# Eight-kilobyte rows for an expert's gate and up weights, paid for with a strided weight load in the token gather

## The chip, the cores and the metric

The kernel runs on one core of one Trainium2 chip. The core has five engines that run side by side: TensorE (PE, matrix products; its weight loads are listed apart as PEld), VectorE (DVE), ScalarE (ACT), GpSimd (POOL) and SyncE (SP), which here only issues transfers. Sixteen DMA engines move data between the chip's memory and the core's on-chip memory. The metric is the device time of one execution in microseconds; lower is better.

## The reference, cut to what matters

One layer over 256 tokens of width 2048: a projection, two mixers (a gated recurrence and a convolution), an output projection with a layer norm, and then a mixture of experts. The experts are what the change touches. There are 32 (4 groups of 8); a router gives each token two experts of one group and two weights.

```
h = silu(x @ w_gate[e]) * (x @ w_up[e])        # x: 2048 wide, h: 512 wide
y = y + (h * weight[token, e]) @ w_down[e]     # back to 2048
out = layer_norm(alpha * x + y)
```

All is float32. Gate, up and down of one expert are 4 MiB each, so the 32 experts hold 384 MiB, and every expert's weights are read.

## The kernel before, in words

**Stages.** Up to about 440 us the kernel runs the projections and mixers, with weights split into two float32r parts. Then it normalises, routes, and goes through the experts two at a time: 16 pairs. An expert takes 64 token slots. An expert with more than 64 tokens gets a further "item" after the pairs, one expert at a time; in this data one item runs. A last layer norm and the store follow.

**Weights.** SP loads expert weights into `ring`, 8 slots of 2 MiB. A gate/up piece is one slot: 512 of the 2048 input rows (a quarter `q`) of gate and of up, one DMA of 1 MiB each (`load_gu`, L370). A down piece is half of the down matrix, two DMAs of 1 MiB (L392). A pair is 8 gate/up pieces and 4 down pieces, so 16 MiB and 8 MiB. Before it loads a slot anew, SP waits until PE has used the slot's old piece (`await_piece`, L395). PE in turn waits on `arrived` before it uses a piece.

The views at L315 and L316 say which row goes to which partition. With `(q k p)`, partition `p` of quarter `q` holds rows 512q + p, 512q + 128 + p, 512q + 256 + p and 512q + 384 + p: four runs of 2 KB (512 floats), far apart in memory. The down view at L317, `(h c p) d`, gives each partition one run of 8 KB (2048 floats) in each DMA.

**Tokens.** `rows` holds the normalised tokens, token by partition, two tiles `t` of 128 tokens. PE gathers a pair's tokens by a product with a one-hot matrix `pick` (`gather`, L1415 to L1430), which also turns them: the stationary operand is 128 columns of `rows`, the moving operand is `pick[:, t, :]` (128 tokens by 128 slots), and the result has input rows on partitions and slots along the row. A quarter is 4 blocks `k` times 2 tiles, 8 products; the four quarters of a pair are 32 products. ACT copies each quarter from PSUM to `xg` (`take_quarter`), and `gate_up` (L1453) uses `xg[:, kk, cols]` against ring row block `k` with kk = 4q + k. So block `k` of a ring piece and block `kk` of `xg` have to hold the same rows, partition by partition; their order among the blocks does not matter to the sum.

**Order on PE in a pair.** Eight gate/up pieces, each followed by one product that scatters a part of the pair before; then gather quarter 0 of the next pair, a transpose of the hidden values, gather quarter 1, the first down piece with gather quarters 2 and 3 in and behind it, a transpose, and the second down piece. All products go through the helper at L1261. A float32 product shows as two MATMUL and two LDWEIGHTS records, so a quarter of the gather is 16 records of each, and a pair has 64.

Names: L370 gate and up DMAs, L392 down DMAs; `psum<-turned,rows` is the gather, `psum<-ring,turned` gate and up, `psum<-ring,scaling` down, `psum<-scaling,turned` the scatter.

Of the kernel before, what the change touches and what calls it, by code (L numbers as in the profile page):

```python
# [26 lines left out]
P = 128  # L27
TT = SEQ // P
# [28 lines left out]
KP = KD // GU_PIECES  # L57
# [33 lines left out]
def build(nc, io, out):  # L91
# [8 lines left out]
    with ctx:  # L100
        def sb(name, shape, dt=f32):
            return ctx.enter_context(nc.sbuf_tensor(name, shape, dt))
# [21 lines left out]
        rows = sb("rows", [P, TT, D])  # L124
# [23 lines left out]
        psum = ctx.enter_context(nc.psum_tensor("psum", [P, 8, 512], f32))  # L148
# [51 lines left out]
        pick = turned[:, 2048:2304].rearrange("p (t s) -> p t s", t=TT)  # L200
# [111 lines left out]
        out_v = out.rearrange("b (t p) d -> (b t) p d", p=P)  # L312
        w_in_v = io["w_in"].rearrange("l (k p) c -> (l p) k c", p=P)
        w_out_v = io["w_out"].rearrange("l (k p) c -> (l p) k c", p=P)
        w_gate_v = io["exp_w_gate"].rearrange("l g e (q k p) f -> (l g e) q p k f", p=P, k=KP)  # L315
        w_up_v = io["exp_w_up"].rearrange("l g e (q k p) f -> (l g e) q p k f", p=P, k=KP)  # L316
        w_down_v = io["exp_w_down"].rearrange("l g e (h c p) d -> (l g e) h c p d", p=P, c=2)  # L317
        gu_slot = [ring[:, s, :].rearrange("p (w k f) -> p w k f", w=2, k=KP) for s in range(RING)]
        down_slot = [ring[:, s, :].rearrange("p (c d) -> p c d", c=2) for s in range(RING)]
# [20 lines left out]
        def split_part(w, j):  # L340

            return w[:, j % 2, :].rearrange("p (k c) -> p k c", k=KD if j < 2 * len(IN_ORDER) else CT)

        def gather_bank(n, q):

            return 4 + q if isinstance(n, int) and n == 0 else 0
# [912 lines left out]
        def _(pe):  # L1259
            def mm(dst, lhs, rhs, first, last):  # L1260
                return nc.tensor.matmul(dst, lhs, rhs, start=first, stop=last)  # L1261
# [92 lines left out]
            for n in range(OUT_CHUNKS):  # L1354
# [14 lines left out]
                for b in range(2):  # L1369
# [6 lines left out]
                    for m, t in ([(m, t) for t in range(TT) for m in range(3)] if by_tile else  # L1376
# [6 lines left out]
                        for k in range(CT):  # L1383
                            ins = mm(psum[:, 2 * (n % 4) + t, 0:CHUNK], part[:, b * CT + k, t * P:(t + 1) * P],
                                     split_part(w, j)[:, k, :], b == 0 and m == 0 and k == 0,
                                     b == 1 and m == 2 and k == CT - 1)
# [8 lines left out]
            for k in range(KD):  # L1395
# [3 lines left out]
                for t in range(TT):  # L1399
                    ins = mm(psum[t * SLOTS:t * SLOTS + n, t, 0:P], router_w[:, k, :], h_t[:, k, t * P:(t + 1) * P], k == 0, k == KD - 1)  # L1400
            ins.then_inc(logits_t, 1)
            pe.wait_ge(logits_copied, 1)
            for t in range(TT):
                at = slice(t * SLOTS, t * SLOTS + n)
                ins = nc.tensor.transpose(psum[:, 2 + t, 0:n], router_t[at, :], ident[at, at])
# [9 lines left out]
            def gather(n, q):  # L1415

                if q == 0:
                    pe.wait_ge(onehot_ready, 2 * n + 1)
                bank = gather_bank(n, q)
                if isinstance(n, int) and n == 0:  # L1420

                    pe.wait_ge(h2_ready, TT)
                else:

                    pe.wait_ge(xg_copied, n * QUARTERS + q)
                for k in range(4):
                    kk = 4 * q + k
                    for t in range(TT):
                        ins = mm(psum[:, bank, k * P:(k + 1) * P], rows[:, t, kk * P:(kk + 1) * P], pick[:, t, :], t == 0, t == TT - 1)
                ins.then_inc(xg_gathered, 1)  # L1430

            def turn_place(n):
# [27 lines left out]
            def body(g, first=False):  # L1460
                for u in range(UNROLL):
# [11 lines left out]
                    if starts:  # L1473
                        gather(0, 0)
                    else:

                        pe.wait_ge(xg_copied, (n + 1) * QUARTERS)
                    for e in range(2):
                        if e == 1:

                            pe.wait_ge(hid_ready, n * 2 + 1)
                        for q in range(GU_PIECES):
                            s = here(e * GU_PIECES + q)
                            if starts and e == 0:

                                pe.wait_ge(xg_copied, q + 1)
                            for k in range(KP):
                                ins = gate_up(s, k, q * KP + k, 1, slice(e * SLOTS, (e + 1) * SLOTS))
                            ins.then_inc(gu_used, 1)
                            if starts and e == 0:  # L1490
                                for later in {0: (1, 2), 1: (3,)}.get(q, ()):
                                    gather(0, later)
                                if q == 2:
                                    turn_place(0)
                            if scatters:
                                r = e * 4 + q
                                if not (isinstance(g, int) and n == 1 and r == 0):

                                    pe.wait_ge(added, (n - 1) * ROUNDS + r)
                                scatter_round(n - 1, r, (u + 1) % 2)  # L1500
                            if e == 1 and q == 1:

                                pe.wait_ge(place_copied, n + 1)
                                turn_hid(n, 0)
                    gather(n + 1, 0)
                    pe.wait_ge(hid_copied, n * 2 + 1)
                    turn_hid(n, 1)
# [118 lines left out]
```

## Time and profile before

| What | us |
|---|---|
| median of 3 runs | 1523.15 |
| lowest and highest run | 1522.89, 1526.76 |
| profiled execution, first to last instruction (the span) | 1518.6 |
| device time around that span (median less span) | 4.6 |
| PE busy in the span | 1323.1 |
| span before the first expert piece on PE | 469.2 |

The profile lists the profiled execution by its span; its own device time is taken as that span and the 4.6 us that the median has around it. A busy PE is not PE at its peak: matmul records overlap and their ends are modelled, so the pace is read from starts, not from busy sums. The DMA share is over 16 engines; it reads 1.04 where they are all busy.

### The profile page before, as it was taken

The page shows a single profiled execution, that of the slowest core. Times are in us where ns is not written, and L with a number is a line of the kernel's source. Part 1 is how long each engine was busy: PE and PEld are TensorE (multiplying, and loading weights), DVE is VectorE, ACT ScalarE, POOL GpSimd, SP SyncE. Part 2 cuts the span into 40 slices and gives each one's busy share as a digit, 9 for nine tenths or more (in the row PEclk, how much of TensorE's full clock was granted, in tenths as well). Part 3 has the DMA queues.
Part 4 walks back from the last instruction along what each step waited for, and adds up shares of the span by engine and source line. Part 5 has one row for each costly group of instructions (what it writes and reads, how often), then busy time and mean ns, then how long its engine had stood idle before and what let it go on. Part 6 is the DMA issues. An engine that isn't in the chain of part 4 may idle for free.

```text
span 1518.6 us, 17651 instructions
## 1 busy us (share of the span) xinstructions
PE 1323.1 (87%) x7140; PEld 716.0 (47%) x7140; DVE 497.6 (33%) x851; ACT 280.5 (18%) x405; POOL 323.5 (21%) x91
## 2 busy tenths in 40 slices
PE   2894657679967999999999999999999999999994
PEld 1894657679964433434334334243342433424331
DVE  4899947993165011111111111111111111110125
ACT  3331223493331101101011011010110101101001
POOL 5583895847870000000000000000000000000002
PEclk7997879889988999999999999999999999999997
DMA  8353325227874999999999999999999999999992
GB/s 248 112 173 105 103 64 167 76 91 262 302 268 173 377 405 389 403 400 391 405 389 403 401 391 405 389 404 401 391 405 389 403 401 391 405 389 403 401 402 107
DMA packets 210515, 477.75 MB, mean 315 GB/s; under 512 B 7207, under 2 KB 56807, under 8 KB 192423
## 3 DMA queue, kind: packets, MB, share of 16 engines
q1 hardware_dynamic: 208944, 471.89, 83.5%
q0 software_dynamic: 960, 5.03, 1.0%
q8 instruction: 32, 0.52, 0.1%
q10 hardware_dynamic: 567, 0.21, 0.1%
q14 instruction: 12, 0.10, 0.0%
HBM read 475.00 MB, written 2.10 MB: 314 GB/s over the span
## 4 chain that ended last, share of the span: by engine, by line
SPq 36%; PE 35%; DVE 17%; DMA 4%; issue 3%; POOL 3%; ACT 2%; DVEq 0%; ACTq 0%
PE psum L1261 35%; SPq L370 32%; DVE scratch L915 8%; SPq L392 4%; POOL w_lo L505 3%; DVE scratch L910 2%; DMA w_raw<-in_w_in 2%; DMA ring<-in_exp_w_down 1%; DMA w_raw<-in_w_out 1%; ACT w_hi L580 1%; DVE scratch L954 1%; DVE scratch L956 1%; DVE scratch L936 0%; DVE act_hi L966 0%; DVE act_lo L868 0%
## 5 line engine op out<-in xcount | busy, mean ns | idle before, releaser
L1261 PE MATMUL psum<-ring,turned 128*64 128x512 f32 x2112 | 481.1, 598 | 20.6 <-DMA ring<-in_exp_w_up 18.4
L505 POOL TENSOR_TENSOR w_lo<-w_raw,w_hi 128x2048 fp32r<-128x2048 f32 x48 | 277.1, 5780 | 132.9 <-ACT w_hi L580 132.8
L1261 PEld LDWEIGHTS psum<-ring,turned 128*64 128x64 f32 x2112 | 142.4, 136 | 333.7 <-issue 276.7
L1151 DVE TENSOR_TENSOR region<-region,psum 128x512 f32<-128x512 f32 x128 | 88.0, 688 | 497.6 <-PE psum L1261 497.6
L1261 PE MATMUL psum<-ring,scaling 128*64 128x512 f32 x1056 | 237.4, 597 | 8.5 <-DMA ring<-in_exp_w_down 8.1
L541 POOL TENSOR_TENSOR region<-region,ring 128x1152 f32<-128x1152 f32 x1 | 3.2, 3204 | 1047.2 <-ACT region L807 1047.2
L1261 PEld LDWEIGHTS psum<-turned,rows 128*128 128x128 f32 x1088 | 129.3, 194 | 48.1 <-issue 35.6
L1261 PE MATMUL psum<-scaling,turned 128*128 128x512 f32 x272 | 150.4, 641 | 0.1
L1261 PE MATMUL psum<-turned,rows 128*128 128x128 f32 x1088 | 139.4, 282 | 8.6 <-ACT turned L741 7.3
L915 DVE SCALAR_TENSOR_TENSOR scratch<-scratch 128x256 f32<-128x256 f32 x256 | 141.2, 630 | 0.0
L1261 PEld LDWEIGHTS psum<-ring,scaling 128*64 128x64 f32 x1056 | 73.4, 137 | 136.8 <-issue 133.4
L580 ACT CAST w_hi<-w_raw 128x2048 fp32r<-128x2048 f32 x48 | 91.1, 1903 | 233.3 <-PE psum L1261 206.1
L1261 PE MATMUL psum<-act_hi,w_lo 128*128 128x256 f32 x512 | 71.6, 296 | 41.2 <-POOL w_lo L505 41.2
L1261 PE MATMUL psum<-act_hi,w_hi 128*128 128x256 f32 x512 | 73.3, 300 | 27.6 <-DVE scratch L924 25.8
L1131 DVE TENSOR_SCALAR turned<-slot_id,rank 128x64 f32<-128x64 f32 (+1 forms) x66 | 12.3, 250 | 246.8 <-PE psum L1435 229.0
L1261 PEld LDWEIGHTS psum<-scaling,turned 128*128 128x128 f32 x272 | 41.2, 188 | 107.2 <-issue 104.7
L1261 PEld LDWEIGHTS psum<-act_hi,w_lo 128*128 128x128 f32 x512 | 68.1, 204 | 42.0 <-POOL w_lo L505 42.0
L741 ACT COPY turned<-psum 128x512 f32<-128x512 f32 x68 | 39.9, 586 | 255.2 <-PE psum L1261 255.2
L751 ACT ACTIVATE turned<-psum 128x256 f32<-128x256 f32 x32 | 12.3, 384 | 392.0 <-PE psum L1261 392.0
L1261 PEld LDWEIGHTS psum<-act_hi,w_hi 128*128 128x128 f32 x512 | 69.6, 208 | 28.9 <-DVE scratch L924 26.4
L1261 PE MATMUL psum<-act_lo,w_hi 128*128 128x256 f32 x512 | 69.0, 289 | 4.0 <-DVE act_lo L868 4.0
L1261 PEld LDWEIGHTS psum<-act_lo,w_hi 128*128 128x128 f32 x512 | 66.2, 199 | 4.3 <-DVE act_lo L868 4.3
(199 smaller groups left out, 747.2 us busy)
## 6 DMA issues: line engine op xcount, KB each, us to landing
ring<-in_exp_w_gate SPq DMA_DIRECT2D x132, 1024.0 KB, 14.1
ring<-in_exp_w_up SPq DMA_DIRECT2D x132, 1024.0 KB, 14.5
ring<-in_exp_w_down SPq DMA_DIRECT2D x132, 1024.0 KB, 17.4
w_raw<-in_w_in SPq DMA_DIRECT2D x16, 2048.0 KB, 9.2
w_raw<-in_w_out SPq DMA_DIRECT2D x8, 2048.0 KB, 8.4
rows<-in_x SPq DMA_DIRECT2D x2, 1024.0 KB, 7.0
scratch<-in_ln_in_g POOLq DMA_DIRECT2D x1, 1024.0 KB, 8.1
scratch<-in_ln_in_b POOLq DMA_DIRECT2D x1, 1024.0 KB, 11.2
```

The source lines that it names most:

```text
L370: sp.dma_start(gu_slot[s][:, w], src[bass.ds(expert, 1), q].rearrange("o p k f -> (o p) k f")).then_inc(arrived[s], 16)
L392: sp.dma_start(down_slot[s][:, c], w_down_v[bass.ds(expert, 1), q, c].rearrange("o p d -> (o p) d")).then_inc(arrived[s], 16)
L505: nc.gpsimd.tensor_tensor(split_part(w_lo, j), raw_part(j), split_part(w_hi, j), ALU.subtract).then_inc(w_lo_ready, 1)
L580: nc.scalar.copy(split_part(w_hi, j), raw_part(j)).then_inc(w_hi_ready, 1)
L741: nc.scalar.copy(xg[:, q * 4:(q + 1) * 4, :], psum[:, bank, :].rearrange("p (k s) -> p k s", k=4)).then_inc(xg_copied, 1)
L751: nc.scalar.activation(sig, psum[:, 1, 0:F // 2], ACT.Silu).then_inc(silu_done, 1)
L910: m = step(V.tensor_scalar(out=dst[c], in0=src[:, c, 0:SEQ], scalar1=w, scalar2=chan[:, b_row + cc:b_row + cc + 1], op0=ALU.mult, op1=ALU. ...
L915: m = step(V.scalar_tensor_tensor(out=dst[c], in0=src[:, c, k:k + SEQ], scalar=w, in1=dst[c], op0=ALU.mult, op1=ALU.add))
L954: link(V.tensor_tensor(drive, drive, a_th, ALU.mult))
L956: ins = V.tensor_tensor_scan(out=state[:, c], data0=a_dec[:, c], data1=drive[:, c], initial=0.0, op0=ALU.mult, op1=ALU.add)
L1151: V.tensor_tensor(dst, dst, psum[:, bank, :], ALU.add).then_inc(added, 1)
L1261: return nc.tensor.matmul(dst, lhs, rhs, start=first, stop=last)
```

## The change

The two views let a partition take four neighbouring rows, one run of 8 KB, in place of four rows 128 apart. Block `k` of a piece then holds rows 512q + 4p + k. The gather follows: for block `k` its stationary operand is every fourth column of the quarter's 512 columns of `rows`, starting at `k`, so the 128 floats that a partition gives are 16 bytes apart in place of side by side.

```
-        w_gate_v = io["exp_w_gate"].rearrange("l g e (q k p) f -> (l g e) q p k f", p=P, k=KP)
-        w_up_v = io["exp_w_up"].rearrange("l g e (q k p) f -> (l g e) q p k f", p=P, k=KP)
+        w_gate_v = io["exp_w_gate"].rearrange("l g e (q p k) f -> (l g e) q p k f", p=P, k=KP)
+        w_up_v = io["exp_w_up"].rearrange("l g e (q p k) f -> (l g e) q p k f", p=P, k=KP)
...
-                for k in range(4):
-                    kk = 4 * q + k
+                rows_by_k = rows[:, :, q * KP * P:(q + 1) * KP * P].rearrange("p t (m k) -> p t k m", k=KP)
+                for k in range(KP):
                     for t in range(TT):
-                        ins = mm(psum[:, bank, k * P:(k + 1) * P], rows[:, t, kk * P:(kk + 1) * P], pick[:, t, :], t == 0, t == TT - 1)
+                        ins = mm(psum[:, bank, k * P:(k + 1) * P], rows_by_k[:, t, k, :], pick[:, t, :], t == 0, t == TT - 1)
```

The instructions of all five engines stay as many and in the same order, with the same waits. On SP each gate and up DMA changes from 128x4x512 to 128x2048, the form that the down DMAs have already.

## Rows read from the trace of the kernel before

**Rows 1.** Windows by stage: length, busy time per engine, clock, DMA share, GB/s.

```profile
core 0: us, PE busy (x) PEld busy (x) DVE busy (x) ACT busy (x) POOL busy (x), PEclk, DMA share, GB/s
0.00:469.16 469.16, 331.12 (x2528) 322.85 (x2529) 334.93 (x500) 170.16 (x183) 315.77 (x89) 0.87 0.50 160
507.76:808.15 300.39, 298.11 (x1391) 117.11 (x1391) 39.91 (x90) 31.89 (x66) 0.00 (x0) 1.00 1.04 396
869.01:1438.18 569.17, 539.62 (x2503) 213.42 (x2503) 71.51 (x160) 57.39 (x118) 0.00 (x0) 1.00 1.04 398
1438.18:1518.60 80.42, 57.31 (x244) 22.43 (x244) 32.95 (x42) 10.81 (x19) 7.74 (x2) 0.90 0.67 264
```

**Rows 2.** Waits of PE, 507 to 860 us: total, times, longest.

```profile
PE psum L1261 <- ACT turned L741: 2.7, 6, 0.5
```

**Rows 3.** Waits of PE, 860 to 1442 us.

```profile
PE psum L1261 <- DMA ring<-in_exp_w_up: 18.4, 33, 0.7
PE psum L1261 <- DMA ring<-in_exp_w_down: 8.1, 10, 0.8
PE psum L1261 <- ACT turned L741: 4.6, 10, 0.5
```

**Rows 4.** Timeline of PE (start us, us, what, idle before): gathers of five pairs.

```profile
507.76 2.05 PE L1261 MATMUL psum<-turned,rows 128*128 128x128 f32 x16 [0.46 <-ACT turned L741]
...
748.05 2.05 PE L1261 MATMUL psum<-turned,rows 128*128 128x128 f32 x16 [0.46 <-ACT turned L741]
750.03 3.65 PE L1261 MATMUL psum<-ring,scaling 128*64 128x512 f32 x16
...
808.15 2.05 PE L1261 MATMUL psum<-turned,rows 128*128 128x128 f32 x16 [0.46 <-ACT turned L741]
...
869.01 2.05 PE L1261 MATMUL psum<-turned,rows 128*128 128x128 f32 x16 [0.46 <-ACT turned L741]
...
1438.18 2.05 PE L1261 MATMUL psum<-turned,rows 128*128 128x128 f32 x16 [0.46 <-ACT turned L741]
1441.06 3.65 PE L1261 MATMUL psum<-ring,scaling 128*64 128x512 f32 x16 [0.83 <-DMA ring<-in_exp_w_down]
```

**Rows 5.** DMA queues, 764 to 788 us: gate and up pieces in flight.

```profile
DMA packets 4676, 9.28 MB, mean 387 GB/s; under 512 B 143, under 2 KB 143, under 8 KB 4676
```

**Rows 6.** DMA queues, 738 to 750 us: down pieces in flight.

```profile
DMA packets 696, 5.05 MB, mean 421 GB/s; under 512 B 80, under 2 KB 80, under 8 KB 80
```

**Rows 7.** The tile ring, SP's issues: ns min/median/max.

```profile
L370 SPq DMA_DIRECT2D ring<-in_exp_w_up x132: 508/2535/8757, 360.2 to 1456.5; - x132
L392 SPq DMA_DIRECT2D ring<-in_exp_w_down x132: 327/502/2651, 472.8 to 1465.1; - x132
```

**Rows 8.** Groups by line and shape: count, busy us, mean ns, idle before.

```profile
L1261 PEld LDWEIGHTS psum<-ring,turned 128*64 128x64 f32 x2112 | 142.4, 136 | 333.7 <-issue 276.7 <-DMA ring<-in_exp_w_up 47.8 <-DVE turned L1159 8.9
L1261 PEld LDWEIGHTS psum<-turned,rows 128*128 128x128 f32 x1088 | 129.3, 194 | 48.1 <-issue 35.6 <-ACT turned L741 11.1 <-DVE turned L1131 1.4
```

**Rows 9.** Timeline of PE and PEld: the first gather quarter of all, and PEld's at 748.05.

```profile
464.61 3.78 PE L1261 MATMUL psum<-turned,rows 128*128 128x128 f32 x16 [1.26 <-DVE turned L1131]
464.61 3.49 PEld L1261 LDWEIGHTS psum<-turned,rows 128*128 128x128 f32 x16 [1.40 <-DVE turned L1131]
...
748.05 1.86 PEld L1261 LDWEIGHTS psum<-turned,rows 128*128 128x128 f32 x16 [0.69 <-ACT turned L741]
```

**Rows 10.** Windows of the tile rows alone, 464 to 469 us.

```profile
core 0: us, PE busy (x) PEld busy (x) DVE busy (x) POOL busy (x), PEclk, DMA share, GB/s
464.00:469.00 5.00, 3.78 (x16) 3.49 (x16) 0.00 (x0) 0.00 (x0) 0.56 0.00 0
```

**Rows 11.** Timeline of SP and DVE in the tail: the last parameter load and its user.

```profile
1466.44 0.55 SPq L448 DMA_DIRECT2D ring<-in_ln_b  x1
...
1502.68 2.35 DVE L1251 SCALAR_TENSOR_TENSOR region<-region,moments,ring 128x2048 f32<-128x2048 f32 x1
```

**Rows 12.** DMA issues of the whole span: KB each, median us to landing.

```profile
ring<-in_ln_b SPq DMA_DIRECT2D x1, 1024.0 KB, 21.0
```

## The prediction

> **What bounds the kernel now.** I read the windows by stage first, then PE's waits, then starts on PE's timeline. The change touches only the expert stage: up to 469.16 us gate and up pieces are hardly used, and PE is bound elsewhere [rows 1]. Inside the expert stage there are two regimes, and the reader should see them in the waits. From 507 to 860 us PE waits for nothing but an ACT copy, 2.7 us in all [rows 2]. From 860 to 1442 us it waits for weights again and again: 18.4 us for gate/up pieces and 8.1 us for down pieces [rows 3].
>
> The pace of each regime comes from one instruction that every pair has, the second gather quarter [rows 4]. Pair 0 has it at 507.76 and pair 5 at 808.15: 300.39 / 5 = 60.08 us a pair, PE's own pace. Pair 6 has it at 869.01 and pair 15 at 1438.18: 569.17 / 9 = 63.24 us a pair. That this is the transfers' pace follows from the queues. While gate and up pieces fly, the DMA engines move 387 GB/s, in packets that are all under 8 KB; while down pieces fly they move 421 GB/s, and 616 of 696 packets are 8 KB or more [rows 5, 6]. The DMA share is 1.04 in both regimes, all 16 engines full [rows 1]. A pair is 16 MiB of the first kind and 8 MiB of the second: 16.78 MB / 387 = 43.35 us, 8.39 MB / 421 = 19.93 us, together 63.28 us against 63.24 measured. So the DMA engines bound the last nine pairs. PE was free of them before only because the ring was filled ahead; the lead was used up at 3.16 us a pair by about 860 us, some 5.9 pairs or 18.6 us of lead.
>
> **The change part by part.**
>
> *The DMAs.* Gate and up move the same bytes in the form of the down DMAs: 1 MiB, each partition one run of 8 KB. I price them by the down rows, so 421 GB/s [rows 6]: a pair is then 25.17 / 421 = 59.78 us, 0.3 us under PE's 60.08. PE becomes the bound for all pairs. The margin is thin but the lead helps: over 15 pairs the lead of 18.6 us allows a transfer pace of 60.08 + 18.6 / 15 = 61.3 us, which needs 16.78 / (61.3 - 19.9) = 405 GB/s for gate and up. Bounds from rows: 387, if the length of the run is not what separates the two kinds (no gain), and 421; I take 421, because the form is then the same.
>
> *The gain.* If PE keeps 60.08 to the end, pair 15's second gather comes at 808.15 + 10 x 60.08 = 1408.95 in place of 1438.18: 29.2 us. Behind it the down piece starts 2.88 us after the gather's start where pair 4 has 1.98 [rows 4]; that gives 0.9 us more. The sum is 30.1 us. More is not to be had in the pairs, as PE's pace is then the limit. The tail of 80.42 us [rows 1] starts earlier and stays as long: its last parameter load is issued at 1466.44, lands 21.0 us later and is used at 1502.68, 15 us of slack [rows 11, 12]; its issue moves earlier with PE.
>
> *Issue on SP.* An up issue takes 2535 ns at the median and up to 8757, a down issue 502 [rows 7]. The long ones are SP held up by full queues, not work. I cost the issues at nothing, as SP runs a ring ahead of PE; if it were no longer so, the price would be in PE's waits for pieces. The saved issue time brings nothing by itself.
>
> *The gather's weight load.* Here is the one cost. 1088 weight loads of 128 columns of `rows` now read floats 16 bytes apart [rows 8]. No row before shows such a load, so I bound it. Side by side, 16 gather records are done in 1.98 us (748.05 to 750.03), 124 ns each, of which the loads are 1.86 / 16 = 116 ns [rows 4, 9]. So the load sets the pace in the gather, and any extra time in it lands on PE's path with nothing to hide it; it would be repaid only where PE waits for DMA, and PE no longer does. A load of 128 columns takes 194 ns and one of 64 columns 136 [rows 8], so 58 / 64 = 0.91 ns a column: a read that takes two turns per column would add 128 x 0.91 = 116 ns. The lower end is nothing (a faster load is excluded: the same 128 elements are read). The upper end is the doubling; the nearest row is the very first quarter, where the granted clock read 0.56, near the lower of its two levels (1.2 of 2.4 GHz), and the loads took 3.49 / 16 = 218 ns, the records 3.78 / 16 = 236 ns [rows 9, 10]. That quarter shows what a doubled pace would look like, though its reason is the clock. Ends: 0 and 1088 x 0.116 = 126 us. They are far apart. I take the value of the nearest row, the same load at full clock, 116 ns and no extra: count of columns is all that changes the load's time in the rows I have.
>
> The Trainium skill has a rule against this (SBUF — State Buffer, Door 1: The DMA port swizzle, the note on cachelines): lines of on-chip memory are 16 bytes, and an access that goes to a new line each time loses speed, as two hits in a line are needed to cover the memory's latency. A step of 16 bytes is one hit per line. By it the sum would not be a gain of 30 us but a loss; no trace of before has a read with such a step, so it is the main rival below.
>
> **Sum.** 1518.6 - 30.1 = 1488.5 us of span, and with the 4.6 us around it 1493 us. Its own range is 1490 to 1502: down 3 for less waiting at the seams, up 9 if gate and up stay a little under 405 GB/s or a load costs a few ns more (1 ns a load is 1.1 us).
>
> **Rivals.**
>
> *The strided load is halved.* Each of 1088 loads takes 116 ns more, PE's pair becomes 60.08 + 64 x 0.116 = 67.5 us, and the transfers, at 59.8, never bind. 1493 + 126 = 1619, less some microseconds where the first load of a quarter runs ahead under the product before it: about 1612 to 1620. For it: nothing in the gather covers the load. Against: no row shows that a step matters. The point of decision is 30.1 us / 1088 = 28 ns a load: above it the kernel is slower than before.
>
> *The strided load costs a part.* An extra of 15 to 80 ns, say half a turn (58 ns): 63 us, so 1493 + 63 = 1556. Below 28 ns it is still a gain, near 28 ns it cancels.
>
> *The transfers don't speed up.* If the difference between 387 and 421 GB/s is not the length of the runs, the pairs stay at 63.24 us and the time at 1523. For it: the two kinds also differ in what PE does meanwhile. Against: PE reads the ring in both, and the packet sizes fall on the same boundaries as the rates.
>
> *The transfers gain less.* At 400 GB/s a pair is 41.9 + 19.9 = 61.9 us; over 15 pairs that is 27 us behind PE, less the lead of 18.6: 8 us lost, 1501. The Trainium skill (DMA: Bandwidth & Descriptors, Why small descriptors are slow) gives each packet three bus cycles on top of one per 32 bytes; as an estimate from that page, 2 KB costs 4.5% and 8 KB 1.2%, so 387 would become about 400. The trace has 421 for 8 KB runs, a larger step than that rule gives; the measurement decides, and the case lies inside the forecast's own range.
>
> **How the numbers follow.** This kernel's runs tell a change from none at about 0.3%, 4.6 us. Forecast, with the smaller DMA gain: 0.50. Load halved: 0.27. Load dearer in part: 0.15, of which 0.02 ends faster, 0.02 within 0.3% and 0.11 slower. No faster transfers: 0.08, within 0.3%. Faster 0.52, same 0.10, slower 0.38. The time is that of the forecast. Cases of both signs are likely, so the range reaches from 1488 to 1619, where the halved load ends; the likeliest case alone has 1490 to 1502.
>
> **What would show it.** Right: the queues near 421 GB/s all through the expert stage with most packets 8 KB or more; PE's waits for weights gone after 860 us; 60.1 us from pair to pair to the end; gather loads at a mean near 194 ns and a quarter in 1.98 us. Wrong: gather loads well over 220 ns and quarters of 3 us or more, pairs above 63.2 us, with SP waiting for PE in place of PE for DMA; or an unchanged 387 GB/s.

## The result, and the profile after

The changed kernel takes 1623.6 us (1623.0 to 1624.7) against 1523.8 us: the ratio is 1.0658, with a 95% interval of 1.0643 to 1.0673. It is 100 us slower, where 30 us faster was forecast.

The windows by stage say where (columns as in [rows 1]: length, busy time of PE, PEld, DVE, ACT and POOL, clock, DMA share, GB/s), here of the changed kernel, cut at the first expert piece and at the second gather quarter of pairs 0 and 15:

```profile
0.00:470.01 470.01, 333.96 (x2528) 325.14 (x2529) 329.26 (x501) 170.03 (x183) 313.83 (x89) 0.89 0.49 159
518.01:1535.33 1017.32, 1010.48 (x4171) 468.39 (x4171) 119.33 (x268) 95.52 (x196) 0.00 (x0) 1.00 0.90 371
1535.33:1621.90 86.57, 64.30 (x244) 28.32 (x244) 32.95 (x42) 10.80 (x19) 7.74 (x2) 0.87 0.36 146
```

The first stage is as long as before (470.01 against 469.16). From pair 0's gather to pair 15's, 15 pairs take 1017.32 us; before it was 930.42 (507.76 to 1438.18, [rows 4]). That is 86.9 of the span's 103.3 us more. Pair 0 up to its gather adds 9.4 (48.0 against 38.6): four gather quarters at 1.95 us, and 1.6 us of the first expert piece, which ran longer at the lower clock (the granted clock from 470 to 475 us is 0.67, and was 1.00 before). The tail adds 6.2 (86.57 against 80.42). The DMA share has fallen from 1.04 to 0.90; the waits below show that the transfers no longer bound the stage.

The groups by shape show who does (columns: line, engine, operation, shapes, count, busy us, mean ns, idle before):

```profile
L1261 PEld LDWEIGHTS psum<-turned,rows 128*128 128x128 f32 x1088 | 260.0, 328 | 46.3 <-issue 32.0 <-ACT turned L741 11.1 <-DVE turned L1131 1.4
L1261 PEld LDWEIGHTS psum<-ring,turned 128*64 128x64 f32 x2112 | 142.0, 137 | 314.3 <-issue 306.2 <-DVE turned L1159 7.9
L1261 PE MATMUL psum<-ring,turned 128*64 128x512 f32 x2112 | 482.7, 599 | 1.7 <-DVE turned L1159 0.9 <-ACT turned L741 0.8
```

The gather's loads take 328 ns in place of 194 [rows 8]; the other loads stay at 137. PE's idle time before gate and up products was 20.6 us, 18.4 of them for weights, and is 1.7 now. The timeline of the changed kernel in pair 4 (start us, us, what, idle before) has the pace, first PE and then PEld:

```profile
788.96 4.00 PE L1261 MATMUL psum<-turned,rows 128*128 128x128 f32 x16 [0.46 <-ACT turned L741]
792.89 3.65 PE L1261 MATMUL psum<-ring,scaling 128*64 128x512 f32 x16
...
788.96 3.81 PEld L1261 LDWEIGHTS psum<-turned,rows 128*128 128x128 f32 x16 [0.69 <-ACT turned L741]
```

A gather quarter took 1.98 us from its start to the next product and takes 3.93 now, 246 ns a record in place of 124. Four quarters a pair make 7.8 us, and the pair is 67.8 us (1017.32 / 15) in place of PE's 60.08. The waits of PE from 507 us on, and of SP, confirm the exchange: PE waits for ACT alone, and SP waits for PE to free slots, 648.4 us for gate and up pieces (24.7 us before, from 520 to 1450 us).

```profile
PE psum L1261 <- ACT turned L741: 7.3, 16, 0.5
...
SPq L370 <- PE psum L1261: 648.4, 92, 20.6
```

The transfers go in longer runs, as they were to. The queues of the changed kernel count 107568 packets on the loading queue, where there were 208944:

```profile
DMA packets 109139, 477.75 MB, mean 295 GB/s; under 512 B 7207, under 2 KB 56807, under 8 KB 57255
q1 hardware_dynamic: 107568, 471.89, 73.5%
```

Faster transfers bring nothing to a stage that PE bounds; whether they are faster by themselves is the first question of the experiments.

### The profile page after: what moved, and what is told of

Its sections match the earlier page's. It is cut to its first block, busy times and chain, and to the rows that moved or that the text cites. A ratio compares the mean times of both kernels' runs of the same rounds, so it can differ in the third digit from the quotient of the medians.

```text
span 1621.9 us, 17651 instructions
## 1 busy us (share of the span) xinstructions
PE 1455.3 (90%) x7140; PEld 846.7 (52%) x7140; DVE 491.6 (30%) x851; ACT 280.3 (17%) x405; POOL 321.6 (20%) x91
## 3 DMA queue, kind: packets, MB, share of 16 engines
q1 hardware_dynamic: 107568, 471.89, 73.5%
## 4 chain that ended last, share of the span: by engine, by line
PE 76%; DVE 13%; POOL 4%; ACT 3%; DMA 2%; issue 1%; SPq 0%; DVEq 0%; ACTq 0%
PE psum L1261 75%; DVE scratch L915 6%; POOL w_lo L505 4%; DMA w_raw<-in_w_in 2%; DVE scratch L910 1%; ACT w_hi L580 1%; DMA w_raw<-in_w_out 1%; ACT turned L741 1%; DVE scratch L954 1%; DVE scratch L956 0%; DVE scratch L997 0%; DVE scratch L936 0%; DVE act_lo L868 0%; DVE region L1254 0%; DVE region L1251 0%
## 5 line engine op out<-in xcount | busy, mean ns | idle before, releaser
L1261 PEld LDWEIGHTS psum<-turned,rows 128*128 128x128 f32 x1088 | 260.0, 328 | 46.3 <-issue 32.0
L1261 PE MATMUL psum<-turned,rows 128*128 128x128 f32 x1088 | 268.6, 401 | 8.6 <-ACT turned L741 7.3
```

## The experiments

Theory A: the step of 16 bytes in the gather's weight load costs all of the loss, and the faster transfers would have given the 30 us. Its rivals: the longer runs bring nothing by themselves (B), the faster transfers help to slow the loads (C), any step costs in proportion (D), the loads are slow for a reason other than their step (E). The first four runs share their runs of before, 1520.97 us.

**Only the weight views changed.**

```
-  w_gate_v, w_up_v: (q k p)        +  (q p k)         # gather as before
```

> Only the two weight views are changed (runs of 8 KB); the gather reads its columns side by side as before, so blocks of tokens and weights no longer hold the same input rows and the output is another one. Theory A (the step of 16 bytes in the gather's weight loads cost the time, and the transfers did gain): gate and up move at 421 GB/s, PE's waits for weights vanish, pairs at 60.1 us, device time 1493 us (1490 to 1502). Theory B (the longer runs bring nothing by themselves; the transfers only look fast in the changed kernel because PE is slow): gate and up stay at 387 GB/s, pairs 63.2 us, 1523 us.

Measured: 1490.99 us, ratio 0.9809 (0.9793 to 0.9826), span 1488.5. The queues from 740 to 800 us, where before mixed 387 and 421 [rows 5, 6]:

```profile
DMA packets 3465, 25.23 MB, mean 421 GB/s; under 512 B 385, under 2 KB 385, under 8 KB 385
```

The gather's loads have the line of before, 194 ns [rows 8]. Pair 0's gather is at 507.81 and pair 15's at 1408.99, 60.08 us a pair, and the span is the 1488.5 us that the prediction's sum gave. PE waits for no weights after 507 us. B falls: the runs alone give the forecast's gain, 30.0 us.

**Only the gather changed.**

```
+  rows_by_k = rows[...].rearrange("p t (m k) -> p t k m", k=KP)     # weight views as before, (q k p)
+  mm(..., rows_by_k[:, t, k, :], pick[:, t, :], ...)
```

> Only the gather is changed (step of four); the weight views are as before with runs of 2 KB, so the output is another one. Theory A: the load alone sets the time: loads at a mean of 328 ns, pairs at 67.8 us, 1622 to 1626 us as in the changed kernel, because transfers at 63.2 us a pair are hidden. Theory C (the faster transfers into on-chip memory take part in slowing the loads): loads clearly under 328 ns and a time under 1610 us.

Measured: 1623.57 us, ratio 1.0672 (1.0654 to 1.0690). The gather's loads have the line that the changed kernel has above, 260.0 us busy and a mean of 328 ns.

The same loads and the same time as the changed kernel (1623.6), with the transfers of before. C falls. The two parts of the change don't add: alone they are worth -30 and +103 us, together +100. With the slower gather PE waits for no weights after 507 us, with runs of 2 KB either, so there is nothing left for the longer runs to save.

**Two neighbouring rows a partition, step of two.**

```
+  "l g e (q j p k) f -> (l g e) q p j k f", j=2, k=2                # runs of 4 KB
+  rows[..., quarter].rearrange("p t (j m k) -> p t j k m", j=2, k=2)    # step of 8 bytes
```

> A partition takes two neighbouring rows, so runs of 4 KB, and the gather reads with a step of two (8 bytes, two reads in each 16 bytes). Theory A in its line form (a load pays when each read goes to a new 16 bytes, and not with two reads in it): loads stay at 194 ns, transfers of gate and up lie between 387 and 421 GB/s, near 410, pairs at 60.1 us, 1493 to 1500 us. Theory D (any step costs, in proportion to it): a step of two costs a third of what a step of four costs, 45 ns a load, 1493 + 49 = 1542 us; or all of it, 1620 us.

Measured: 1500.10 us, ratio 0.9863 (0.9847 to 0.9880). Loads, queues from 740 to 800 us, and a gather of pair 4:

```profile
L1261 PEld LDWEIGHTS psum<-turned,rows 128*128 128x128 f32 x1088 | 136.0, 198 | 48.0 <-issue 35.5 <-ACT turned L741 11.1 <-DVE turned L1131 1.4
...
DMA packets 5455, 24.80 MB, mean 413 GB/s; under 512 B 380, under 2 KB 380, under 8 KB 4476
...
752.69 2.15 PE L1261 MATMUL psum<-turned,rows 128*128 128x128 f32 x16 [0.46 <-ACT turned L741]
```

A step of 8 bytes costs 4 ns in the mean load, a quarter takes 2.08 us to the next product (at 754.77), and pairs take 60.47 us (510.82 to 813.18 for five), 0.4 us more than side by side. Runs of 4 KB move at 413 GB/s in a stretch that mixes them with the 8 KB of down, which is enough for PE to stay the bound. D falls in both its forms. The first expert piece ran at the lower clock for longer here (5.50 us, and 3.65 with only the weight views changed), some 2 us that the change does not explain; with them the time lies at the upper end of what was expected.

**Tokens stored by block.** The tokens are rearranged once, in passes that were there already, so that the loads need no step.

```
-  pool: rows[t] = rows[t] * gain1          +  staged[t] = rows[t] * gain1     # a tile that is free then
-  add:  rows[t] = rows[t] + shift1         +  by_block(rows[t]) = by_row(staged[t]) + by_row(shift1)
-  pool: total[t] = ALPHA * rows[t]         +  by_row(total[t]) = ALPHA * by_block(rows[t])
   # weight views (q p k), gather as before; by_row goes with a step of four, by_block side by side
```

> Runs of 8 KB, and the tokens are stored once in block order (the multiply by the gain writes to a free tile, the two adds of the shift read it with a step of four and write rows in block order, the multiply by alpha writes back in the old order), so the gather's loads read side by side again. Theory A: loads at 194 ns, pairs at 60.1 us, 1493 us plus what the strided adds cost: they took 6.0 us on DVE and 6.4 us on POOL before, and if a step of 16 bytes doubles them the DVE one puts at most 6 us on the path: 1493 to 1503 us. Theory E (the loads are slow for a reason other than the step, such as the memory that the transfers write meanwhile): loads stay near 328 ns, about 1620 us.

Measured: 1500.01 us, ratio 0.9865 (0.9849 to 0.9882). Loads are at 194 ns again, so E falls. Against the weight views alone 9.0 us are missing, and they are all ahead of the experts: the first piece is at 478.12 us in place of 469.21. The timeline of DVE and POOL there, in this kernel:

```profile
443.47 7.45 DVE L1092 TENSOR_TENSOR rows<-scaling,region 128x2048 f32<-128x2048 f32 x1
...
451.29 7.39 DVE L1098 TENSOR_TENSOR rt<-rt 128x8 f32<-128x8 f32 x1
458.92 3.55 DVE L1083 SCALAR_TENSOR_TENSOR rt<-rt 128x4 f32<-128x4 f32 x2
...
462.70 3.38 DVE L1087 TENSOR_TENSOR rt<-rt 128x8 f32<-128x8 f32 x1
...
447.36 11.29 POOL L538 TENSOR_TENSOR rows<-scaling,region 128x2048 f32<-128x2048 f32 x1
458.75 7.50 POOL L541 TENSOR_SCALAR region<-rows 128x2048 f32<-128x2048 f32 x2
```

Before, POOL's add took 6.42 us; read with a step of 16 bytes it takes 11.29. A router instruction of DVE on 8 numbers a partition takes 7.39 us and ends when POOL's add ends. POOL's multiply by alpha, which now writes with a step of 16 bytes, takes 7.50 us in place of 3.76, and two more small DVE instructions beside it take 3.55 (a group of two) and 3.38.

**The cost against the step.** Two kernels, each run once, with before at 1522.06 us beside them, take the step to 12 and to 32 bytes.

```
+  rows[:, t, s:s + 382:3]                                                # step of 3
```

> The kernel before, with the gather's stationary operand read at a step of 3 floats (12 bytes; the columns are not the ones wanted, so the output is another one). 128 reads then touch 96 lines of 16 bytes. Theory A1 (a load takes the longer of its columns, 116 ns, and its new lines, about 1.95 ns each from the step of four): 96 lines are 187 ns, 71 more than the columns, so loads at a mean near 265 ns, pairs near 64.7 us, about 1575 us. Theory A2 (free up to 16 bytes, doubled from there on): loads at 194 to 200 ns and about 1523 us.

```
+  rows[:, t, half].rearrange("p (m k) -> p k m", k=8)[:, kk % 8, :]         # step of 8
```

> The kernel before, with the gather's stationary operand read at a step of 8 floats (32 bytes; other columns than wanted, another output). Theories A1 and A2 (what counts is a new line for each read, and a step of four has that already): loads at 328 ns as with a step of four, about 1623 us. Theory D (the cost grows with the step): loads far over 328 ns, near 600, about 1900 us.

Measured: 1558.4 us at a step of 3, 1627.4 us at a step of 8. The loads, step of 3 and then step of 8:

```profile
L1261 PEld LDWEIGHTS psum<-turned,rows 128*128 128x128 f32 x1088 | 195.8, 261 | 47.2 <-issue 34.6 <-ACT turned L741 11.1 <-DVE turned L1131 1.4
...
L1261 PEld LDWEIGHTS psum<-turned,rows 128*128 128x128 f32 x1088 | 265.2, 334 | 46.2 <-issue 32.0 <-ACT turned L741 11.1 <-DVE turned L1131 1.4
```

| step, bytes | lines of 16 bytes in 128 reads | mean load, ns | us for a quarter |
|---|---|---|---|
| 4 | 32 | 194 | 1.98 |
| 8 | 64 | 198 | 2.08 |
| 12 | 96 | 261 | 2.98 |
| 16 | 128 | 328 | 3.93 |
| 32 | 128 | 334 | 4.00 |

The loads fit A1: from 64 lines on each new line costs 2.0 to 2.1 ns ((261 - 198) / 32 and (328 - 261) / 32), from 32 to 64 lines the load hardly changes, and from 16 to 32 bytes it grows by 6 ns only. A2, which had a step of 12 bytes free, and D fall. The expected 1575 us at a step of 3 was too high: it put the 71 ns on the pace of the records, but the pace goes from 124 to 186 ns (2.98 / 16), 62 more. Over 1088 loads that is 10 of the 17 us; the rest is not explained.

**The hold-up on VectorE taken away.** In the kernel with tokens stored by block, and in the kernel before as a control:

```
-  pool: add of shift1 to tile 1            +  dve: the same add, behind the router's mask
                                            +  pool.wait_ge(onehot_ready, 2)    # ahead of ALPHA * rows
```

> The kernel that stores the tokens by block, with the second tile's add of the shift moved from GpSimd to VectorE behind the router's mask, and GpSimd's multiply by alpha held until the one-hots are done. Theory F (GpSimd's long strided add held up VectorE's small router instructions, 14 us of them, which is why storing by block gave 1500 and not 1491 us): those instructions fall to some 0.2 us each, the first expert piece comes at about 469 us or earlier, 1488 to 1493 us. Theory G (the strided adds are themselves what is long): the first piece stays at about 478 us, 1500 us.

> The kernel before with the same move of the add to VectorE and nothing else: a control for the run above. Theory F: VectorE's small router instructions lose some 6.7 us of waiting, the add puts back 2.3, so the experts start 3 to 7 us earlier; but the transfers bound the later pairs and have their own start, so the time falls by 0 to 7 us, to 1516 to 1523. Theory G: no change, 1523.

Measured: 1488.67 us, ratio 0.9784 (0.9768 to 0.9801), and for the control 1515.63 us, 0.9966 (0.9952 to 0.9980). The same DVE instructions in the first of them:

```profile
450.15 0.17 DVE L1097 TENSOR_TENSOR rt<-rt 128x8 f32<-128x8 f32 x1
...
450.55 0.24 DVE L1082 SCALAR_TENSOR_TENSOR rt<-rt 128x4 f32<-128x4 f32 x2
...
454.93 3.77 DVE L1114 TENSOR_TENSOR rows<-scaling,region 128x2048 f32<-128x2048 f32 x1
```

7.39 us have become 0.17, and the first piece is at 466.46. F holds in the main: POOL's long work held DVE's small instructions. The add alone is half of it, though: the run also takes the multiply by alpha out of the way, and in the timeline above 7.2 of the 13.7 us of waiting go with the add and 6.5 with the multiply. G has a small part: the strided add on DVE takes 3.77 us alone, where the control's add side by side takes 2.28, and the control's first piece comes at 463.32. Of the 33.4 us that this version gains, the control gains 6.4 without the change. It is the fastest version here, and no part of the computation is left out.

## Why the prediction was wrong, step by step

- **What bounds the kernel before: held.** The pace of 60.08 us for PE and of 63.24 for the transfers was read rightly. The run with the weight views alone goes on at 60.08 us to pair 15.
- **The transfers at 421 GB/s: held.** With runs of 8 KB the queues move 421 and 420 GB/s in two kernels, over 60 us that hold gate, up and down, as the down rows said. The prediction's estimate from bus cycles, near 400, was too low by 5%.
- **Issue on SP at nothing: held.** The median of an up issue fell from 2535 to 382 ns with only the views changed, so most of it was waiting.
- **The gain of 30.1 us: held as a term.** With the views alone the span is 1488.5 us, the sum's own number, and the time 1490.99. The 4.6 us that the sum put around the span were too many: each execution that is listed with its span has 1.9 to 2.2.
- **The gather's weight load at no extra: this is the step that failed.** It went to 328 ns, 134 more, and the records to 246 ns, 122 more. 68 quarters by 1.95 us are 133 us; less the 30 us of waiting for weights that the slower PE no longer has, that is 103 us, and the span grew by 103.3. The choice between ends of 0 and 116 ns was made by "the nearest row", a load at the same clock, though that row differs in the one thing that the change alters. It was nearest in name only.
- **The reason given beside that choice** was that the count of columns is all that changes a load's time in the rows. That was true of the rows at full clock and said nothing of the step, as no row had another one.
- **The rival was right and its price a little short.** The halved load was given 0.27 and 1612 to 1620 us. The upper end took 0.91 ns a column from two load means; measured it is 1.05 (134 / 128), so 1623.6 us lies above the range's 1619. The point of decision, 28 ns a load, was passed more than four times over.
- **That nothing covers the load: held,** and it is why 122 of the 134 ns show in the pace.

The Trainium skill (SBUF — State Buffer, Door 1: The DMA port swizzle, the note on cachelines) has a line of 16 bytes and asks for two hits in each. The runs agree on both: 8 bytes is free but for 4 ns, 12 bytes pays for half of the way, 16 and 32 bytes pay the same. The upper bound worked out from the trace and the rule stood on the same side, and the row chosen for the lower end had no step in it: the upper end deserved the greater chance.

## What to carry to other kernels

When a layout is changed for the transfers, look at who reads the data on chip, and at the bytes between two reads of one partition. On TensorE's float32 weight load, 8 bytes apart cost 2% and 16 bytes apart 69% in the mean load, and the latter halved the pace of the gather. If a step cannot be kept under 16 bytes, pay it once in a pass over the data rather than in each of 1088 loads, and place that pass where no other engine waits. Before pricing an operation that no row shows, ask in which respect the nearest row is near.

## What the runs showed of the hardware

- **The strided load does not get slower with the clock.** The changed kernel's first quarter ran at a granted clock of 0.50, the lower level of 1.2 GHz, after PE had waited for VectorE (15.35 us and, just before it, 1.27). Its window (tile rows alone) has 16 loads in 3.81 us, and 16 loads of pair 4 at full clock take 3.81 us too (788.96, above). Side by side, the lower level cost 3.49 against 1.86 us [rows 9, 10]. The kernel with only the gather changed has the same two figures. At a step of 12 bytes the first quarter's loads took 3.49 us and those at full clock 2.85, so there the lower clock does cost. This fits A1, a load that takes the longer of its columns and its new lines; at 16 bytes the engine's clock is not what limits it.

```profile
464.00:470.00 6.00, 4.10 (x16) 3.81 (x16) 0.00 (x0) 0.00 (x0) 0.50 0.00 0
```

- **A step of 16 bytes costs other engines too.** On DVE, alone, an add of 2048 columns took 3.77 us in place of 2.28; on POOL 11.29 in place of 6.42, both with a wait behind DVE's own add in them, so that the step's price there is not shown.
- **A long GpSimd instruction stops VectorE.** An instruction on 8 numbers a partition took 7.39 us, 4.00 in the kernel before, and 0.17 in both kernels without POOL's add beside it. The Trainium skill (SBUF — State Buffer, Who interferes with whom) says that a VectorE instruction with both inputs in SBUF contends with a GpSimd one that reads SBUF, the on-chip memory; the trace agrees.
